# The order of products in the blocks that follow a norm: half by half, or pair by pair

**Trace summary.** How to read it: one execution, slowest core, us unless ns; L and a number is a source line. 1 busy time by engine, 2 the same in 40 slices (tenths; PEclk the granted TensorE clock), 3 DMA queues, 4 the chain that set the end, 5 groups by cost and what they waited for, 6 DMA issues and landing times.

```text
span 946.6 us, 17770 instructions
## 1 busy us (share of the span) xinstructions
PE 893.9 (94%) x7084; PEld 855.4 (90%) x7084; DVE 684.8 (72%) x857; ACT 463.6 (49%) x623; POOL 84.5 (9%) x140
## 2 busy tenths in 40 slices
PE   2699989899999999899999999999999999999996
PEld 2488879899999999799999999888989999999996
DVE  4889888788897887766665556765587777775665
ACT  2348464466663335466653334544565444444445
POOL 2210148211110110000000000000000000000000
PEclk9899999999999999999999999999999999999998
DMA  9895754499996886277655553844435655655531
GB/s 340 301 358 185 243 200 158 139 318 320 327 359 232 311 305 218 74 238 222 222 200 178 181 188 119 254 135 134 134 109 166 201 188 182 199 166 177 162 119 44
DMA packets 156603, 196.64 MB, mean 208 GB/s; under 512 B 5341, under 2 KB 143116, under 8 KB 156556
## 3 DMA queue, kind: packets, MB, share of 16 engines
q1 hardware_dynamic: 142732, 145.64, 48.1%
q0 software_dynamic: 13824, 50.34, 14.2%
HBM read 194.90 MB, written 1.06 MB: 207 GB/s over the span
## 4 chain that ended last, share of the span: by engine, by line
PE 77%; DVE 10%; ACT 5%; DMA 4%; issue 3%; SPq 1%; POOL 0%; ACTq 0%; DVEq 0%; POOLq 0%
PE G L595 14%; PE G L597 14%; PE G L596 14%; PE A L595 7%; PE A L597 7%; PE A L596 7%; DVE w_lo L1215 3%; ACT w_hi L1897 2%; PE G L677 2%; PE G L678 2%; PE G L679 2%; PE A L737 2%; DMA ada_raw<-in_ada_w_dram 1%; DMA sinks<-in_attn_sinks_dram 1%; DVE ada_acc L1234 1%
## 5 line engine op out<-in xcount | busy, mean ns | idle before, releaser
L1215 DVE TENSOR_TENSOR w_lo<-raw,w_hi 128x2048 fp32r<-128x2048 f32 x135 | 307.0, 2274 | 159.3 <-ACT w_hi L1897 158.8
L1897 ACT ACTIVATE w_hi<-raw 128x2048 fp32r<-128x2048 f32 x135 | 256.5, 1900 | 246.5 <-PE G L597 130.0
L595 PE MATMUL G<-h_hi,w_hi 128*128 128x256 f32 x864 | 248.8, 288 | 9.3 <-DVE h_lo L1360 6.8
L596 PE MATMUL G<-h_lo,w_hi 128*128 128x256 f32 x864 | 245.1, 284 | 0.0
L597 PE MATMUL G<-h_hi,w_lo 128*128 128x256 f32 x864 | 245.0, 284 | 0.0
L595 PEld LDWEIGHTS G<-h_hi,w_hi 128*128 128x128 f32 x864 | 166.2, 192 | 15.6 <-DVE h_lo L1360 6.5
L596 PEld LDWEIGHTS G<-h_lo,w_hi 128*128 128x128 f32 x864 | 166.4, 193 | 0.2 <-issue 0.2
L597 PEld LDWEIGHTS G<-h_hi,w_lo 128*128 128x128 f32 x864 | 166.3, 193 | 0.0
L595 PE MATMUL A<-u_hi,w_hi 128*128 128x256 f32 x512 | 145.3, 284 | 1.6 <-DVE X L1338 1.2
L596 PE MATMUL A<-u_lo,w_hi 128*128 128x256 f32 x512 | 144.1, 282 | 0.0
L597 PE MATMUL A<-u_hi,w_lo 128*128 128x256 f32 x512 | 144.1, 281 | 0.0
(11 more groups left out here) (349 smaller groups left out, 1389.7 us busy)
## 6 DMA issues: line engine op xcount, KB each, us to landing
raw<-in_mlp_w_dram SPq DMA_DIRECT2D x64, 1024.0 KB, 5.5
ada_raw<-in_ada_w_dram POOLq DMA_DIRECT2D x88, 512.0 KB, 5.3
raw<-in_w_in_dram SPq DMA_DIRECT2D x14, 1024.0 KB, 5.0
raw<-in_w_up_dram SPq DMA_DIRECT2D x11, 1024.0 KB, 5.3
raw<-in_w_gate_dram SPq DMA_DIRECT2D x11, 1024.0 KB, 5.4
raw<-in_attn_w_in_dram SPq DMA_DIRECT2D x9, 1024.0 KB, 10.3
raw<-in_w_down_dram SPq DMA_DIRECT2D x8, 1024.0 KB, 5.2
raw<-in_attn_w_out_dram SPq DMA_DIRECT2D x4, 1024.0 KB, 5.2
```

What stands on the lines that cost most here:

```text
L595: pe.matmul(dst, wh, ah, start=start, stop=False)
L596: pe.matmul(dst, wh, al, start=False, stop=False)
L1215: dve.tensor_tensor(w_lo[n % 2][:, 0:k, :], raw[n % RAW][:, 0:k, :], w_hi[n % 2][:, 0:k, :].bitcast(F32), ALU.subtract).then_inc(lo_done, 1)
L1897: act.activation(w_hi[n % 2][:, 0:k, :], raw[n % RAW][:, 0:k, :], ACT.Copy).then_inc(hi_done, 1)
```

**Starting point.**

- median of 3 runs: 947.66 us
- the profiled execution's own time: 948.3 us
- its span: 946.6 us
- TensorE matmul (PE) busy: 893.9 us, 94%
- TensorE weight load (PEld) busy: 855.4 us, 90%
- VectorE (DVE) busy: 684.8 us, 72%
- ScalarE (ACT) busy: 463.6 us, 49%
- granted clock, mean: 0.991
- chain that ended last, by engine: PE 77%; DVE 10%; ACT 5%; DMA 4%; issue 3%

**Computes.**

```python
for layer in range(2):
    shift, scale, gate = ada_modulation(c, ada_w[layer, 0], ada_b[layer, 0])
    h = rms_norm(x, norm_w[layer, 0]) * (1.0 + scale) + shift
    y = hybrid_attention_mixer(h, ...) if layer % 2 == 0 else multiscale_pool_mixer(h, ...)
    x = x + gate * y
    shift, scale, gate = ada_modulation(c, ada_w[layer, 1], ada_b[layer, 1])
    h = rms_norm(x, norm_w[layer, 1]) * (1.0 + scale) + shift
    x = x + gate * (square(relu(h @ mlp_w1[layer])) @ mlp_w2[layer])
x = rms_norm(x, final_norm_w)
h = rmsnorm(x, attn_norm)
proj = h @ w_in
...
```

**Modification.** A block with `split` has a path of its own. It goes through the pairs of tiles, and for each pair through both halves of the columns, 12 matmuls in all, before it waits for the next pair. Both halves are gathered in the same bank at the same time; only the first matmul of the block has `start`. The number of matmuls and what they read stay as they were. Blocks without `split` are unchanged.

```diff
             def feature_block(n, u, split=None, i=0, order=range(KT)):
                 block_ready(n, i)
                 g_empty(u, i)
+                if split:
+                    for a in range(0, KT, 2):
+                        pe.wait_ge(h_ready, 4 * SPLIT[split] + a // 2 + 1)
+                        for m in range(2):
+                            cols, o = slice(m * P, m * P + P), halves(G[u % 4])[:, m, :]
+                            for k in order[a:a + 2]:
+                                wh, wl = w_hi[n % 2][:, k, cols], w_lo[n % 2][:, k, cols]
+                                pe.matmul(o, wh, h_hi[:, k, :], start=m == 0 and k == order[0], stop=False,
+                                          skip_group_check=True)
+                                pe.matmul(o, wh, h_lo[:, k, :], start=False, stop=False, skip_group_check=True)
+                                last = pe.matmul(o, wl, h_hi[:, k, :], start=False, stop=k == order[-1],
+                                                 skip_group_check=True)
+                    last.then_inc(block_used, 1)
+                    return
                 for m in range(2):
                     last = feature_tile(n, halves(G[u % 4])[:, m, :], slice(m * P, m * P + P),
-                                        [(k, k) for k in order], h_hi, h_lo, split=split if m == 0 else None)
+                                        [(k, k) for k in order], h_hi, h_lo)
                 last.then_inc(block_used, 1)
```

**Predicted.** The prediction took TensorE to bound the kernel after its first 46 us. Gains of 1.8 (first MLP), 1.8 (second MLP) and 1.0 us (mix blocks) made 4.6 us, so 947.7 - 4.6 = 943.1 us, range 940.8 to 946.2.

**Outcome.** The kernel needs nearly the same time, 0.38% less.

| | before | after |
|---|---|---|
| median of 14 runs each, side by side | 950.11 us (947.1 to 951.78) | 946.42 us (943.83 to 951.61) |
| ratio after to before | | 0.9962, 95% interval 0.9948 to 0.9977 |
| the profiled execution's own time | 948.3 us | 951.61 us |
| its span | 946.6 us | 949.9 us |
| TensorE matmul busy | 893.9 us | 896.1 us |

The change makes the kernel 0.38% faster: 950.11 x 0.0038 = 3.6 us, by the interval 2.2 to 4.9 us (the two medians differ by 3.69 us). The three runs of before that the prediction started from had a median of 947.66 us; eleven more put it at 950.11 us.

A forecast was written before the change was run, and what follows sets the result against it.

The forecast's parts named there:

- Twelve products behind each pair, and a block 1.8 us shorter: Blocks behind the three norms with a shift: 12 products per pair fill TensorE's waits, each block ending 1.8 us earlier.
- The second MLP keeps its 1.8 us: Block behind the second MLP's norm: the 1.8 us won at TensorE should stay, counted whole in the sum.
- The first projection's 1.8 us go: First projection: its 1.8 us most likely lost, the waits there leading through VectorE and an 8.77 us modulation weight transfer.
- The first MLP keeps its 1.8 us, or some goes: First MLP: 1.8 us counted, though dense transfers may take some; if lost, 944.9 us in all.
- About 1 us behind the mixers, nothing in the projection of the last layer: Both mix blocks: about 1 us together, bounded by 1.2 us of waits; last layer's projection next to nothing, its weights coming last.
- The other side: Changed buffer releases move weight loads onto modulation weight transfers, a late one stalls TensorE: about 949 us; slower by over 0.3%: 0.02.

**Why the prediction was wrong.**

**The outcome and its main cause.** The change took 3.6 us from the kernel (2.2 to 4.9), 0.38%. The cause is time in which TensorE stood between two pairs of normed tiles: with twelve products to do on each pair instead of six, its waits for `h_lo` fell from 6.8 + 1.2 us to 2.1 us, with no other work changed. What of it was kept, by eight traces (before, after, and six kernels with the new order in one place alone or with a further change): 0.8 us from the second MLP's first product to the end (547.11 us before, 546.30 after), and 0.7 us in the block behind the attention mixer (that block to the first MLP took 34.3 us in the mean of four traces with the old order, 33.6 in four with the new; the four old ones lie between 33.8 and 34.8, so this is less firm). At the first MLP 1.3 us are held for 790 matmuls (97.3 us in the mean of three traces, 96.0 in four); how much of them passes the wait for the modulation's sums isn't settled. These three are 2.8 us, inside the interval; without the third they are 1.5 us, below it. So no trace follows the whole gain to the end. With the new order in one place alone the ratios were 1.0004 (first projection), 0.9994 (first MLP) and 0.9995 (second MLP), each with an interval of 0.0016 to 0.0019 to either side, so that these runs tell no single place from nothing.

**The time.** 943.1 us was forecast, 940.8 to 946.2; measured were 946.42 us. The forecast's gain of 4.6 us lies within the interval of the measured one. The forecast stood on 947.66 us, the median of three runs; fourteen have 950.11 us, 2.45 us more, and a gain that came out 0.9 us smaller (3.69 between the medians) is added to it: together 3.3 us, where the range had 3.1 above the forecast. Most of the miss is thus the starting point, an error of three runs and not of the mechanism; from 950.11 us the same gain would have given 945.5. The step that failed is known from the traces and not from this number.

**Twelve products behind each pair, and a block 1.8 us shorter.** The forecast had the block end 1.8 us earlier behind each of the three norms. Right, at all three norms: from the first of the block's products to its last took 8.04 us before and 6.18 after.

**The second MLP keeps its 1.8 us.** This is the step that failed: a term of 1.8 us in the sum, of which 0.4 us were kept. The block ended 1.9 us sooner, but TensorE then waited 1.23 us for the next block's `w_lo`, the rest of its weights that VectorE forms, which before had been ready just 0.6 us ahead of need. From this norm to the next it took 207.55 us, before 207.96. With this order in that block alone the same wait was there (1.22 us) and the end moved by 0.3 us; with the order everywhere and the next block's weights made ahead of the norm the wait was gone, and 1.7 us were kept from norm to norm. I had read when the pairs arrive, and not what the next block waits for.

**The first projection's 1.8 us go.** Right in the median, as far as it can be told. With the order changed in that block alone, the block was 1.8 us shorter and the ratio 1.0004 (0.9987 to 1.0020), which leaves at most 1.2 us kept. Over the 272 matmuls from this block on the means are 40.1 us with the new order (five traces) and 40.2 us with the old (three). The reason given, a chain through VectorE and a transfer, is not shown: the five go from 38.2 to 42.1 us, so that some may keep the head start, and the two longest have behind their waits in the attention a granted clock of 0.58 to 0.85 where the six others have 1.00.

**The first MLP keeps its 1.8 us, or some goes.** 1.5 us were won when the next block began, 1.4 kept a block later. With this block alone changed the ratio was 0.9994 (0.9977 to 1.0011), which fits all and nothing. When the first MLP was given 64 matmuls less, TensorE came 2.6 us further ahead and the kernel was no faster than with the change (0.9984, 0.9968 to 0.9999, against 0.9962). In the second MLP the same cut won 3.0 us at TensorE, all kept to the end. So a head start of that size in the first MLP is not kept whole. What takes it stays open. Part may go into TensorE's wait for the modulation's sums, 1.7 us in the mean of three traces with the old order in this block and 2.5 in four with the new, and into the lower clock that was granted behind that wait in four of the five traces in which it was 2.3 us or longer. That the transfers of modulation weights are behind it was only argued: in this MLP VectorE waited for them 3.7 us before and 10.2 us in the profiled execution after, but also 7.6 us in a trace with the old order here and 4.9 us in one with the new order.

**About 1 us behind the mixers, nothing in the projection of the last layer.** Right within 0.1 in the mean: 0.7 us behind the attention, 0.26 us behind the last mixer (its block to the last matmul took 242.16 us, then 241.90), 0.1 us in the projection (the stretch to the next block took 6.03 us, then 5.94). The gain behind the attention was forecast from idle time alone. It varies more than that (33.8 to 34.8 us with the old order), and in part it is clock: TensorE runs that block partly at the lower one.

**The other side.** The case for a slower kernel was a late transfer of modulation weights that makes TensorE wait. The wait for the sums of these weights did grow, from 0.9 to 3.3 us in the profiled executions; but in two other traces with the old order in this MLP it was 1.8 and 2.3 us as well, and the whole change made the kernel faster.

**What to carry to other kernels.**

When a block is made shorter at one engine, read how early the next block's inputs were before: beyond that slack nothing is won there. Here 0.6 us of slack cut 1.9 us to 0.4, and moving the preparation of the next weights into VectorE's idle time ahead of the norm gave 1.3 us more in that stretch. And when single sites are worth less than the runs spread, compare stretches between the same two instructions over all traces: those that repeat within 0.2 us can be judged by one trace, those that vary by 3 us with the same code can't be. For these it helps to take the wait and the granted clock behind it apart. And a forecast of 0.5% needs a better starting point than three runs that lie 2.4 us apart.

**What was not expected of the hardware.**

Behind the attention TensorE stood idle for 1.83 us up to 139.06 and for 0.80 us up to 141.55, and its granted clock fell to the lower of its two levels, 1.2 GHz. The windows of before (stretch, us, busy time and instructions of PE, PEld, DVE, ACT, POOL, then clock, DMA share, GB/s):

```profile
138.00:142.00 4.00, 2.06 (x16) 1.68 (x17) 3.38 (x6) 2.35 (x6) 3.58 (x6) 0.96 0.01 4
142.00:145.00 3.00, 3.00 (x16) 2.96 (x15) 1.85 (x4) 2.85 (x3) 2.62 (x6) 0.50 0.00 0
145.00:148.00 3.00, 3.00 (x26) 3.00 (x26) 1.89 (x1) 0.87 (x1) 2.92 (x2) 0.99 0.00 0
```

Between 142 and 145 us TensorE is busy all of the time and gets 16 matmuls done where it has 26 in the next 3 us. When the clock falls isn't the same in each trace: this block took 7.5 to 9.0 us with the old order, 7.1 to 7.3 us with the new one.

The second is how much some stretches beside the transfers of the modulation weights vary from one execution to the next with the same code, and how much of it is clock. The 272 matmuls from the first projection on took 38.2 to 42.1 us, whereas from the second MLP to the end it was the same within 0.16 us in 547. The 250 matmuls of the first MLP with the wait for the modulation's sums took 32.1 to 35.8 us. Less that wait they took 31.1 us in four traces and 32.3 to 32.6 us in the four in which the clock fell behind it: about 1.3 us on top of the wait. In these four TensorE had waited 2.3 to 3.3 us; in one of the others it had waited 2.7 us, and the clock stayed at 1.00.
